# A hybrid decoder layer on eight cores: all low parts of the split operands on VectorE, and a new order of arrival for x

**Profile.** How to read it: one execution, slowest core, us unless ns; L and a number is a source line. 1 busy time by engine, 2 the same in 40 slices (tenths; PEclk the granted TensorE clock), 3 DMA queues, 4 the chain that set the end, 5 groups by cost and what they waited for, 6 DMA issues and landing times.

```text
span 266.1 us, 3997 instructions; the slowest of 8 cores (257.4 to 266.1 us)
## 1 busy us (share of the span) xinstructions
PE 241.3 (91%) x1617; PEld 218.2 (82%) x1617; DVE 152.8 (57%) x228; ACT 118.3 (44%) x163; POOL 109.0 (41%) x92
## 2 busy tenths in 40 slices
PE   6299989999999959999999998969999999889691
PEld 5278879899999736887799998868989999779591
DVE  0368657365279615528695890584795854645604
ACT  1376598265146076432255092212349307442312
POOL 4000006608990042510002659940815954959300
PEclk9689999999999997999799999997999999999998
DMA  4999999983004840000083315300073439400002
GB/s 90 238 277 328 346 321 350 320 289 142 1 2 100 203 170 2 0 0 2 0 325 150 102 58 166 149 4 0 10 305 121 197 128 357 149 2 0 2 0 79
DMA packets 10258, 36.51 MB, mean 137 GB/s; under 512 B 1024, under 2 KB 3072, under 8 KB 7680
## 3 DMA queue, kind: packets, MB, share of 16 engines
q1 hardware_dynamic: 9520, 35.17, 39.1%
q10 hardware_dynamic: 720, 1.08, 2.1%
HBM read 34.68 MB, written 0.52 MB: 132 GB/s over the span
## 4 chain that ended last, share of the span: by engine, by line
PE 54%; DMA 11%; ACT 10%; DVE 10%; POOL 7%; SPq 4%; issue 2%; POOLq 0%; DVEq 0%; ACTq 0%
PE ps L532 36%; DMA m_raw<-in_mem_t 8%; POOL ht L471 4%; POOL wvs_lo L471 3%; DMA w_raw<-in_w_in 3%; ACT w_hi L955 3%; PE ps L919 2%; PE ps L928 2%; SPq L379 2%; PE ps L673 2%; DVE q_in L1344 2%; DVE k_m L1361 2%; PE ps L684 2%; SPq L375 1%; PE ps L653 1%
## 5 line engine op out<-in xcount | busy, mean ns | idle before, releaser
L471 POOL TENSOR_TENSOR w_lo<-w_raw,w_hi 128x512 fp32r<-128x512 f32 x40 | 54.6, 1395 | 88.4 <-ACT w_hi L955 88.4
L532 PE MATMUL ps<-ht,w_hi 128*128 128x512 f32 x192 | 52.7, 425 | 6.0 <-DVE ht L1214 6.0
L532 PEld LDWEIGHTS ps<-ht,w_hi 128*128 128x128 f32 x192 | 38.2, 206 | 14.7 <-issue 7.0
L532 PE MATMUL ps<-w_hi,ht 128*128 128x256 f32 x320 | 42.7, 285 | 0.0
L532 PEld LDWEIGHTS ps<-w_hi,ht 128*128 128x128 f32 x320 | 40.0, 191 | 0.2
L955 ACT ACTIVATE w_hi<-w_raw 128x2048 fp32r<-128x2048 f32 (+1 forms) x17 | 27.4, 1610 | 21.8 <-DMA w_raw<-in_w_in 17.4
L532 PE MATMUL ps<-ht,w_lo 128*128 128x512 f32 x96 | 25.7, 408 | 0.0
L471 POOL TENSOR_TENSOR wvs_lo<-wvs_raw,wvs_hi 128x528 fp32r<-128x528 f32 x4 | 8.1, 2062 | 38.7 <-ACT wvs_hi L955 38.7
L532 PE MATMUL ps<-w_lo,ht 128*128 128x256 f32 x160 | 22.4, 283 | 0.0
L532 PEld LDWEIGHTS ps<-ht,w_lo 128*128 128x128 f32 x96 | 18.5, 197 | 3.8
L532 PEld LDWEIGHTS ps<-w_lo,ht 128*128 128x128 f32 x160 | 20.6, 192 | 0.0
(11 more groups left out here) (262 smaller groups left out, 428.2 us busy)
## 6 DMA issues: line engine op xcount, KB each, us to landing
w_raw<-in_w_in SPq DMA_DIRECT2D x10, 1024.0 KB, 7.2
x_raw<-in_x_t SPq DMA_DIRECT2D x8, 512.0 KB, 16.4
w_raw<-in_w_mem_kv SPq DMA_DIRECT2D x2, 1024.0 KB, 19.0
xr<-in_x SPq DMA_DIRECT2D x2, 1024.0 KB, 25.6
xr<-in_x SPq DMA_DIRECT2D x1, 2048.0 KB, 18.9
wk_raw<-in_w_in SPq DMA_DIRECT2D x2, 1024.0 KB, 7.3
wt_raw<-in_w_in SPq DMA_DIRECT2D x2, 1024.0 KB, 5.8
x_raw<-in_w_out SPq DMA_DIRECT2D x2, 1024.0 KB, 9.0
```

Source lines behind the costliest of these rows:

```text
L471: ins = pool.tensor_tensor(lo[:, ks, :], raw[:, ks, :], hi[:, ks, :].bitcast(F32), ALU.subtract)
L532: last = pe.matmul(dst, stat(i, k), move(j, k), start=(n == 0), stop=(n == 3 * KT - 1))
```

**Timings so far.**

- median of three runs: 268.64 us (267.0 to 269.28)
- the profiled execution: 267.88 us
- span of its slowest core (core 6): 266.1 us (cores 257.4 to 266.1)
- busy on it: PE, PEld: 241.3, 218.2 us
- busy on it: DVE, ACT, POOL: 152.8, 118.3, 109.0 us

**Task.**

```
h = rmsnorm(x, g_pre);  u = h @ w_in                       # 1024 x 1024 @ 1024 x 4104
q_m,k_m,v_m,o_m,z_m,i_m,f_m, q_s,k_s,v_s,z_s, q_c,z_c = split(u)
qk  = silu(causal_dwconv(concat(q_m, k_m)))                 # width 4
h_m = sigmoid(o_m) * head_rmsnorm(mlstm(q_m, k_m, v_m, i_m, f_m))   # 4 heads x 128
h_s = head_rmsnorm(stick_breaking(q_s, k_s, v_s))           # 4 heads x 64, strictly causal
k_c, v_c = split(rmsnorm(mem, g_mem) @ w_mem_kv)            # 256 memory tokens
h_c = head_rmsnorm(softmax(q_c k_c / 8) v_c)                # 4 heads x 64
y = concat(h_m * silu(z_m), h_s * silu(z_s), h_c * silu(z_c)) @ w_out
out = x + rmsnorm(y, g_post)                                # all float32
```

**Patch.**

- Every low part of a panel is made by DVE, whole, in one order with the high parts (`SPLIT` for both); POOL keeps its constants alone. The scalings of `k_s` (two of 128x1024) and of `k_c`, `v_c` move from POOL to DVE. The low parts are placed by hand between DVE's other steps.
- 24 warm-up matmuls instead of 10. ACT issues the fetch of the scale vectors `pt` before the key weights.
- `x` comes by single feature blocks for all tokens (rows of 4 KB), the first in two halves. The four key groups go on together: block by block, first with the high part of `x`, then with its low part; the low parts of the weights in between and at the end.
- The broadcasts of `rsx` are transposes instead of matmuls.
- PE's order: `q_sc` before the first key part; memory scores one key part earlier; the first stick-breaking scores two key parts earlier; `oz0` before value tile 0; the last state sum and own values behind the first eight matmuls of `o_m1`. Some banks and ACT's order of high parts, copies and sigmoids change with it.

```diff
-HI_ORDER = ["mem_k", "mem_v", "v_s", "k_m0", "q_s", "q_c", "q_m0", "v_m0", "k_m1", "q_m1", "z_c", "z_s", "v_m1",
-            "o_m0", "z_m0", "o_m1", "z_m1", "out2", "out3", "out0", "out1"]
-LOW_POOL = ["v_s", "k_m0", "q_c", "q_m0", "v_m0", "k_m1", "q_m1", "z_c", "z_s", "v_m1", "o_m0", "z_m0", "o_m1",
-            "z_m1", "out2", "out0", "out1"]
-LOW_DVE = ["mem_k", "mem_v", "q_s", "out3"]
-PIECE = 2
+SPLIT = ["mem_k", "mem_v", "v_s", "k_m0", "q_s", "q_c", "q_m0", "v_m0", "k_m1", "q_m1", "z_c", "z_s", "v_m1",
+         "o_m0", "z_m0", "o_m1", "z_m1", "out2", "out3", "out0", "out1"]
...
+BANK |= {f"v_m1_{OWN}": 1, "oz0": 0}
+BANK |= {f"v_m1_{t}": (1, 2, 3)[t % 3] for t in range(OWN)}
+BANK |= {"oz1": 0, "out_b": 3, "out_a": 2}
...
-WARM_UP = 10
+
+X_PARTS = [(0, slice(0, HALF)), (0, slice(HALF, S))] + [(k, slice(0, S)) for k in range(1, KT)]
+
+WARM_UP = 24
...
-            for n in range(KT // 2):
-                ks = slice(2 * n, 2 * n + 2)
-                sp.dma_start(x_raw[:, ks, 0:HALF], x_t[0][:, ks, :]).then_inc(s_xt[n], 16)
             fetched.append("k_s")
-            for n in range(KT // 2):
-                ks = slice(2 * n, 2 * n + 2)
-                sp.dma_start(x_raw[:, ks, HALF:S], x_t[1][:, ks, :]).then_inc(s_xt[KT // 2 + n], 16)
+            for n, (k, tok) in enumerate(X_PARTS):
+                sp.dma_start(x_raw[:, k, tok], x_t[:, k, tok]).then_inc(s_xt[n], 16)
...
-            def low(name):
-                assert name == LOW_POOL[len(lowered)], name
-                lowered.append(name)
-                pool.wait_ge(w_hi, HI_ORDER.index(name) + 1)
-                raw, hi, lo = w_raw(name), w_part(name, 0), w_part(name, 1)
-                for k in range(0, KT, PIECE):
-                    ks = slice(k, k + PIECE)
-                    ins = pool.tensor_tensor(lo[:, ks, :], raw[:, ks, :], hi[:, ks, :].bitcast(F32), ALU.subtract)
-                ins.then_inc(w_lo, 1)
...
+            def keys_of(half, a, first, end):
+                features(f"k_s{half}{a}", "k_s", a, slice(HALF * half, HALF * half + HALF), first, end)
+
+            def keys_low(n):
+                pe.wait_ge(ks_lo, n + 1)
+                for half in range(2):
+                    for a in range(2):
+                        keys_of(half, a, LOW + 2 * n, LOW + 2 * n + 2)
+
+            for k in range(KT):
+                if k % 2 == 0:
+                    pe.wait_ge(ks_hi, k // 2 + 1)
+                for i, ready in enumerate((hi_done, lo_done)):
+                    for half in range(2):
+                        pe.wait_ge(ready, k + 2 if k else half + 1)
+                        for a in range(2):
+                            keys_of(half, a, 2 * k + i, 2 * k + i + 1)
+                if k in (4, 6):
+                    keys_low(k // 2 - 2)
+            pe.wait_ge(ks_lo, KT // 2)
             for half in range(2):
-                tok = slice(HALF * half, HALF * half + HALF)
-                for n in range(KT // 2):
-                    if half == 0:
-                        pe.wait_ge(ks_hi, n + 1)
-                    for k in (2 * n, 2 * n + 1):
-                        pe.wait_ge(lo_done, KT * half + k + 1)
-                        for a in range(2):
-                            features(f"k_s{half}{a}", "k_s", a, tok, 2 * k, 2 * k + 2)
-                    if n:
-                        if half == 0:
-                            pe.wait_ge(ks_lo, n)
-                        for a in range(2):
-                            features(f"k_s{half}{a}", "k_s", a, tok, LOW + 2 * n - 2, LOW + 2 * n)
-                if half == 0:
-                    pe.wait_ge(ks_lo, KT // 2)
                 for a in range(2):
-                    features(f"k_s{half}{a}", "k_s", a, tok, LOW + KT - 2)
+                    keys_of(half, a, LOW + 4, 3 * KT)
...
-                        last = pe.matmul(bank(4 + m // 4, P, P * (m % 4)), rsx[:, m:m + 1].broadcast_to([P, P]),
-                                         ident[:, :], start=True, stop=True)
+                        last = pe.transpose(bank(4 + m // 4, P, P * (m % 4)), rsx[:, m:m + 1].broadcast_to([P, P]),
+                                            ident[:, :])
...
+            tokens("q_sc", ("q_s", "q_c"), OWN)
             key_part(0, 0, 0)
-            tokens("q_sc", ("q_s", "q_c"), OWN)
             gate_sums()
+            queries_turned()
             key_part(0, 0, 1)
-            queries_turned()
             maxima_turned()
+            mem_scores()
             key_part(0, 0, 2)
-            mem_scores()
             maxima_spread()
             key_part(0, 1, 0)
+            sb_scores(0)
+            mem_turn(0)
             key_part(0, 1, 1)
             key_part(0, 1, 2)
-            sb_scores(0)
-            mem_turn(0)
...
+            tokens("oz0", ("o_m0", "z_m0"), OWN)
             values(1, 0)
-            tokens("oz0", ("o_m0", "z_m0"), OWN)
...
-            act.dma_start(w_raw("k_s")[:, 0:2, :], w_in[IN_PANELS.index("k_s")][:, 0:2, :]).then_inc(s_ks[0], 16)
             act.dma_start(pt[:, :], params).then_inc(s_par, 16)
-            for n in range(1, KT // 2):
+            for n in range(KT // 2):
...
+            keys_high(0)
+            act.wait_ge(s_par, 16)
+            for n in range(3):
+                x_high(n)
+            for n in range(1, KT // 2):
+                keys_high(n)
+                x_high(2 * n + 1)
+                x_high(2 * n + 2)
...
+            for t in range(4):
+                values_scaled(t)
+            low("k_m0")
+            values_scaled(4)
+            low("q_s")
+            values_scaled(5)
+            low("q_c")
+            dve.wait_ge(bc_ready, 1)
+            dve.wait_ge(ks_copied, 4)
+            for m in range(2):
+                dve.tensor_tensor(k_s[:, m, :], k_s[:, m, :], rs_bc[:, :], ALU.mult).then_inc(ks_scaled, 1)
+            values_scaled(6)
+            low_part_of_keys(0)
+            values_scaled(7)
...
             ins.then_inc(lf_ready, 1)
-            low_part_of_keys(0)
-            low_part_of_keys(1)
+            low_part_of_keys(2)
+            low_part_of_keys(3)
+            dve.wait_ge(bc_ready, 2)
+            dve.wait_ge(kc_copied, 4)
+            dve.tensor_tensor(k_c[:, :, :], k_c[:, :, :], rm_bc[:, :].unsqueeze(1).broadcast_to([P, 2, NM]), ALU.mult)
+            dve.tensor_tensor(v_c[:, :, :], v_c[:, :, :], rsx[:, NT:NT + 2].unsqueeze(2).broadcast_to([P, 2, H * DA]),
+                              ALU.mult).then_inc(kc_scaled, 1)
...
+            low("q_m0")
+            sb_scan(0)
+            sb_share(0)
...
             sb_share(1)
+            low("v_m0")
...
             sb_turned(3, 0)
+            low("k_m1")
             sb_turned(3, 1)
...
+            low("q_m1")
+            low("z_c")
+            low("z_s")
             dve.wait_ge(cols_ready, 1)
             weighted_keys(0, 0)
...
             conv_taps("q", 2)
+            low("v_m1")
             first_values(0)
...
             conv_taps("k", 2)
+            low("o_m0")
...
             conv_scale("k", 3)
+            low("z_m0")
             conv_taps("k", 3)
-
-            dve.memset(v_m[1][:, :, :, DH:VW], 1.0).then_inc(ones_set, 1)
+            turned_low(1, yt_sc, HALF, H)
             conv_gate("k", 3)
-            turned_low(1, yt_sc, HALF, H)
-            weighted_keys(1, 0)
+            low("o_m1")
             gate_pair(0)
             pair_factors(0)
             pair_out(0)
+            low("z_m1")
+            weighted_keys(1, 0)
+            low("out2")
             weighted_keys(1, 1)
+            low("out3")
             weighted_keys(1, 2)
             turned_low(2, yt_m[0], PW, 0)
             weighted_keys(1, 3)
+            low("out0")
             decayed_scores(1)
-            low("out3")
+            low("out1")
```

161 lines of the change are left out of this document (58 added, 103 removed).

**Estimate beforehand.** The prediction took TensorE's line of matmuls as the bound, with its stops and clock drops to win. Its terms, 1.4 + 0.5 + 1.1 + 0.5 + 2.1 + 1.65 + 1.2 + 2.0 = 10.5, took 267.9 to 257.4 us, range 251.5 to 264.

**After the run.** Change in run time: -4.3%.

The kernel after takes 256.07 us in the median (255.62 to 257.68, four runs), the kernel before beside it 267.82 (266.40 to 269.28, four runs); the ratio is 0.957, 95% interval [0.950, 0.965]. That is 11.75 us; 10.5 were forecast (257.4, range 251.5 to 264.0).

What follows compares the result with a forecast made beforehand.

Steps and rivals of the forecast that it cites:

- First `kw` wait, 2.1, and the drop, 1.65: Key-weight wait behind scalings held up beside GpSimd's pieces, and the half-clock stretch after it: both go, 2.1 and 1.65 us.
- Second `kw` wait, 1.2: Later key-weight wait, behind `pair_out(0)`, with GpSimd at work on `z_m1` and `out2`: gone without GpSimd, 1.2 us (bounds 0 and 1.2).
- Last panel, 2.0: Wait for `out0` and `out1`: gone, as VectorE is quicker and ScalarE raises both panels earlier, 2.0 us.
- Broadcasts, 1.1: Ten `rsx` broadcasts as transposes instead of fp32 matmuls take 1.1 us off TensorE's line.
- Start, 1.4: 4 KB rows of `x` move faster than 2 KB rows, so `m_raw` lands earlier: 1.4 us (bounds 0 and 2.6).
- Scores' wait, 0.5 gained with 2.2 left: Wait for `pc` at the stick-breaking scores shrinks from 2.7 to about 2.2 us: 0.5 gained (bounds -3.7 to 4.2).
- `w_vs`, 0.5: TensorE's wait for GpSimd's low part of `w_vs` goes, as VectorE makes it during the memory stage: 0.5 us.
- VectorE's load: VectorE receives 43 us of new work, is busy 196 of 266 us, and still idle for a quarter.
- the first (no wait at the scores): Rival, chance 0.14: scores don't wait, the drop there goes, and the start brings 2.6 us: 252.5 us.
- The second: Rival, chance 0.10: keys run at half clock because `x` by feature blocks makes TensorE pause: 262.7 us.
- third: Rival, chance 0.09: waits stay and change owner, a low part standing where GpSimd slowed VectorE: 264.4 us, or 265.8.
- fourth: Rival, chance 0.07: VectorE's order bounds the values stage, scores 14.4 us later, later gains remain: 275.3 us.

Runs made afterwards that it cites:

- lows_back: The kernel after with its 17 low parts on GpSimd again, four pieces each; 263.17 us, ratio 0.986 to the kernel before.
- start_back: The kernel after with the old start: x by feature pairs and token halves, ten warm-up matmuls, scale vectors second; 255.02 us, ratio 0.958.
- the second set: Follow-up runs on another chip, with idle work on GpSimd or waits of TensorE taken away; the kernel before took 272.27 us there.
- order_turned: The kernel after with TensorE's old order up to the first scores and a turned share's copy ahead of a VectorE scaling; 257.06 us, ratio 0.942.

**Why the prediction was right, step by step.**

- **First `kw` wait, 2.1, and the drop, 1.65: right, with the cause shown.** Where VectorE was held for 5.0 us the wait is there, where it was held for 1.3 it isn't, in two kernels; without GpSimd it is on no core. The drop of 3.4 us behind it, on four cores before, is gone.
- **Second `kw` wait, 1.2: right in size; the cause I gave is seen, but it isn't the only way to close the wait.** I took GpSimd, and VectorE was held for 2.9 us just ahead of that wait. But with GpSimd's low parts back, and the hold with them, the wait stayed away. What is left of the change at that place is the order: the product of `o_m1` now lies ahead of the state's update. It is enough by itself, by exclusion. Whether GpSimd's going would have done it alone isn't shown, as no run undid the order.
- **Last panel, 2.0: right in size; of my two reasons one was enough.** With GpSimd making `out0` and `out1` the wait is still gone, as ScalarE raises the panels earlier: GpSimd's last low parts end at 230.8 in lows_back (core 5), at 248.6 before. That VectorE is quicker was not needed; whether it would have done alone isn't shown.
- **Broadcasts, 1.1: right.** 1.14 in the mean, and 1.25 us on the path instead of 2.23.
- **Start, 1.4: too large, and its reason was wrong.** `m_raw` lands at 30.2 instead of 31.6 in the mean of the cores, 1.4 earlier as forecast. But with the rows of 2 KB back it lands at 30.7 (start_back), and rows of 2 KB moved as fast as those of 4 KB in the same stretch. The two rates of the earlier trace rows differ for another reason, which no run shows. Row size is worth nothing that can be seen. What there is shows in the first 12 us of the transfers. The memory keys begin 0.7 earlier (35.7 for 36.4; 0.5 and 1.1 in the two experiments), because the keys in front are now late themselves. In the kernel after this is lost again at the scores, by the wait and the drops behind it; in the old order it arrives at the end.
- **Scores' wait, 0.5 gained with 2.2 left: the failed step.** The chain was pulled forward by more than I took: the last `ks_low` ends at 78.1, not 79.5, and the scores come free at 89.8, not 91.2. The wait left is 0.98 on core 5, 0.84 in the mean, 1.21 before. The size was taken from core 6, where the wait was 2.70; in the mean of the cores it had 1.2 to lose. And I had the trade wrong: I counted the pulled-forward chain and the two key parts set behind the scores as one step. With the chain alone, in the old order, the wait is zero on all cores, so moving the key parts was a loss. My lower bound had such a loss, but only for a chain that is not pulled forward.
- **`w_vs`, 0.5**: gone, but only the core of the earlier trace rows had it.
- **VectorE's load.** Forecast 196 us busy, measured 166.5. I had added the new work (43 forecast, some 40 measured) to 152.8 us that contained 26.5 of being held. The claim that it has room was right by a wider margin.
- **Not foreseen:** a wait of 0.7 us at a projection (L684 of before, for a bank that ScalarE empties), on every core, is gone too; it came back with GpSimd's low parts (0.7 at L660 of lows_back). Also gone is 0.6 at the state sums (L769 of before), and it stays away in lows_back.

The sum was near in part by luck, because errors offset. Up to the scores the mean of the cores gained 2.7 instead of 3.5. Behind them it gained 8.4 instead of 7.0. The forecast waits brought 5.0 there (first `kw` 1.8, as one core did not have it, second 1.2, panel 2.0). The two that were not foreseen brought 1.3, and the half-speed stretches 1.2 for a forecast 1.65. The last 0.9 is not assigned.

Of the rivals, the first (no wait at the scores) needed the old order, and then gave 252.1, for which 252.5 was worked out; that it is so near is luck too, since the sum had 2.6 for the start. The second did not happen: the granted clock below full lasts 1.3 us in the first 40 in the mean of the cores, 6.8 before, and 5.1 with the old start. TensorE pauses before some of the feature blocks, and three cores had one drop of 3.4 us there, but none stayed at the low clock. The warning of the Trainium skill ("TensorE: Matmul & The Clock Gate", section "HAM oscillation"), which spoke for this rival, was hardly put to the test: TensorE paused once to four times on a core in the keys, for 2.7 us at most, and not before every block. The third and fourth are excluded: no wait over 1 us has a new owner, and the last `ks_low` ends 7.9 us earlier, not 6 later.

**What to carry to other kernels.**

Before counting how busy two engines are, look for operations of one that take several times their own length: where VectorE reads two tensors from SBUF beside back-to-back GpSimd work, its busy time can contain the other's. A wait whose end hangs on a chain with a transfer in it, and the drops behind it, can swallow a gain in front: here 1.1 us. So shift the chain and the work that covers it separately, and measure each. A wait of a microsecond on the bounding engine can cost more than itself, by the clock behind it; closing two small ones brought the cores from 4.7 to 8.9 us apart to 2.6 to 5.2.

**What the runs showed of the hardware that was not expected.**

- The hold of VectorE can last over several GpSimd instructions: 5.01 to 5.04 us over a row of four pieces of 1.25 each, or only to the end of the current piece (1.30), with the same code on cores side by side. Where VectorE has a long operation of this kind (a tap of 1.28) the two take turns, and each takes longer: 2.2 for the tap, 2.27 for the piece (kernel before, core 6, from 188 to 195 us).
- Small operations of VectorE with one input in SBUF are held too: 1.23 us for a TENSOR_SCALAR of 128x8 beside a GpSimd piece, 0.17 without.
- TensorE's clock has a third level here. On the chip of the second set, stretches of 5 to 22 us (with idle work on GpSimd up to 80) ran at 0.81, in pairs of neighbouring cores at the same moments; the order_turned kernel there, on core 7:

```profile
31.00:52.00 21.00, 21.00 (x131) 19.68 (x130) 14.13 (x18) 14.44 (x25) 0.00 (x0) 0.81 0.99 335
53.00:61.00 8.00, 8.00 (x68) 8.00 (x67) 4.31 (x11) 5.50 (x8) 0.00 (x0) 1.00 0.66 221
```

TensorE is busy in every moment of both. The Trainium skill, "TensorE: Matmul & The Clock Gate", section "Seeing it yourself", describes a limit to 13/16 for a whole die from three busy cores on; these traces show the level, but for pairs of cores and not for as long as the load lasts, and the traces of the other two sets don't show it at all.
